# A feed-forward's second projection as seven block products on halves, in a two-block transformer kernel

**Profiler page.** The page is one execution under the profiler, slowest core; times in us unless marked ns, Lnnn a source line. Parts: engine busy times, 40 slices in busy tenths (PEclk is TensorE's granted clock), DMA queues, the critical chain, the costliest instruction groups (busy, mean ns, idle before and its releaser), DMA issues.

```text
span 2806.8 us, 43746 instructions
## 1 busy us (share of the span) xinstructions
PE 2696.0 (96%) x16680; PEld 2364.3 (84%) x16680; DVE 1394.9 (50%) x2066; ACT 979.3 (35%) x1560; POOL 916.5 (33%) x396
## 2 busy tenths in 40 slices
PE   7998899999899999999999999999999999999998
PEld 5787688887699998888999999988987777788887
DVE  5665523324589685434352232597884343523222
ACT  4445423323433333433332232323224343333322
POOL 2211444444334121112444444343221113444444
PEclk9998999999899999989999999999999999999999
DMA  4120222222122111101222222222111012222223
GB/s 150 64 84 28 79 102 91 97 96 90 68 74 91 46 61 50 44 23 46 91 91 91 91 90 90 96 90 76 46 53 55 31 38 74 92 90 98 94 93 112
DMA packets 61792, 215.07 MB, mean 77 GB/s; under 512 B 8144, under 2 KB 8144, under 8 KB 61648
## 3 DMA queue, kind: packets, MB, share of 16 engines
q1 hardware_dynamic: 56192, 198.80, 20.2%
q10 hardware_dynamic: 5024, 12.82, 1.4%
q0 software_dynamic: 432, 1.43, 0.2%
HBM read 210.85 MB, written 2.16 MB: 76 GB/s over the span
## 4 chain that ended last, share of the span: by engine, by line
issue 64%; POOLq 33%; PE 1%; DVE 0%; POOL 0%; DVEq 0%; ACT 0%; ACTq 0%
POOLq L535 32%; POOLq L114 1%; PE ps L593 0%; PE ps L594 0%; PE ps L595 0%; DVE H L1722 0%; POOLq L533 0%; DVEq L1859 0%; POOL wl L534 0%; DVE M L1858 0%; POOL M L540 0%; PE ps L767 0%; POOL arena L545 0%; ACT L1408 0%; PE ps L633 0%
## 5 line engine op out<-in xcount | busy, mean ns | idle before, releaser
L534 POOL TENSOR_TENSOR wl<-stage,wh 128x1024 fp32r<-128x1024 f32 x374 | 907.5, 2427 | 1849.7 <-ACT wh L1125 1846.9
L593 PE MATMUL ps<-Uh,wh 128*128 128x264 f32 (+1 forms) x2640 | 895.6, 339 | 27.3 <-DVE Ul L1725 11.7
L594 PE MATMUL ps<-Ul,wh 128*128 128x264 f32 (+1 forms) x2640 | 864.4, 327 | 0.0
L595 PE MATMUL ps<-Uh,wl 128*128 128x264 f32 (+1 forms) x2640 | 862.6, 327 | 0.0
L1125 ACT ACTIVATE wh<-stage 128x1024 fp32r<-128x1024 f32 x374 | 396.6, 1060 | 1328.0 <-PE ps L595 1324.9
L593 PEld LDWEIGHTS ps<-Uh,wh 128*128 128x128 f32 x2640 | 503.8, 191 | 89.6 <-issue 12.8
L595 PEld LDWEIGHTS ps<-Uh,wl 128*128 128x128 f32 x2640 | 501.8, 190 | 42.7
L594 PEld LDWEIGHTS ps<-Ul,wh 128*128 128x128 f32 x2640 | 503.9, 191 | 40.2 <-issue 2.4
L594 PE MATMUL ps<-HIDl,wh 128*128 128x512 f32 (+1 forms) x1024 | 347.5, 339 | 0.0
L595 PE MATMUL ps<-HIDh,wl 128*128 128x512 f32 (+1 forms) x1024 | 346.3, 338 | 0.0
L593 PE MATMUL ps<-HIDh,wh 128*128 128x512 f32 (+1 forms) x1024 | 346.2, 338 | 0.0
(11 more groups left out here) (327 smaller groups left out, 3547.4 us busy)
## 6 DMA issues: line engine op xcount, KB each, us to landing
stage<-w SPq DMA_DIRECT2D x374, 512.0 KB, 3.4
arena<-bias_rows ACTq DMA_DIRECT2D x16, 448.0 KB, 5.1
arena<-w_mla ACTq DMA_DIRECT2D x8, 384.0 KB, 2.9
H<-xT SPq DMA_DIRECT2D x8, 256.0 KB, 6.4
out<-H ACTq DMA_DIRECT2D x8, 256.0 KB, 2.8
arena<-pT SPq DMA_DIRECT2D x1, 512.0 KB, 8.4
arena<-pairs POOLq DMA_DIRECT2D x1, 512.0 KB, 4.1
arena<-causal POOLq DMA_DIRECT2D x1, 320.0 KB, 3.1
```

Of the source, the lines that this page charges most:

```text
L534: pool.tensor_tensor(wl[:, j, :], stage[:, j, :], wh[:, j, :].bitcast(F32), ALU.subtract).then_inc(w_split, 1)
L593: pe.matmul(dst, w_lead, tok.part(a_lead, h), start=(k == 0), stop=False)
L594: pe.matmul(dst, w_lead, tok.part(a_rest, h), start=False, stop=False)
L595: mm = pe.matmul(dst, w_rest, tok.part(a_lead, h), start=False, stop=(k == len(acts) - 1))
```

**Old kernel.**

| what | value |
|---|---|
| time, median of 3 | 2819.94 us (2808.21 to 2820.07) |
| span of the profiled execution | 2806.8 us |
| TensorE busy | 2696.0 us (96%), 16680 matmuls |
| TensorE weight loads busy | 2364.3 us (84%) |
| VectorE / ScalarE / GpSimd busy | 1394.9 / 979.3 / 916.5 us |
| granted clock in the feed-forwards of the second block | 1.00 |
| DMA | 215.07 MB, 77 GB/s mean |

**Reference program.**

```python
D = 1024; D_FF_2 = 4096          # 528 tokens in layer 0, of which 512 are kept in layer 1
for l in range(2):
    ...
    x = x + mix @ w_out[l]
    h2 = rms_norm(x, norm2_g[l])
    x = x + jnp.square(jax.nn.relu(h2 @ w_ff1[l])) @ w_ff2[l]
return x[:, N_META:]
```

**Modification.** In three of the four groups of the second block's feed-forward (both layers) the second projection, a 1024x1024 matrix times 1024 features by all tokens, is cut in halves in all three of its dimensions, and is made of seven block products instead of eight, in the manner of Strassen and Winograd. VectorE forms four sums of blocks of the activations and, for each pair of output tiles, four sums of weight blocks (`first_sums` has two, `second_sum` and `third_sum` one each); leading parts and rests are then taken of blocks and sums, those of the weights by ScalarE and GpSimd in steps of 512 columns. Seven steps of twelve matmuls make a pair of output tiles; PSUM banks 4 to 7 hold them, and VectorE adds or subtracts each step's bank to `H`, one half of the tokens at a time. The weights of these projections come through a ring of their own, issued by ScalarE. The order of the first projection's tiles is changed to 0, 4, 1, 5, 2, 6, 3, 7 in these groups. The fourth group is as before.

```diff
-N2_CHUNKS = 8 + 24 + 4 + 16 + 12 + 8 + 16 * FF_GROUPS
+N2_FF = 8 * (FF_GROUPS - 1) + 16
+N2_CHUNKS = 8 + 24 + 4 + 16 + 12 + 8 + N2_FF
+
+
+STEPS = 7
+PAIRS = KD // 2
+FF_PAIRS = PAIRS * (FF_GROUPS - 1)
+SPLIT_ORDER = [m + half * PAIRS for m in range(PAIRS) for half in range(2)]
...
+        HALF = T // 2
+        sumh = at("sumh", [4, PAIRS, HALF], col_hid, F32R)
+        suml = at("suml", [4, PAIRS, HALF], col_arena, F32R)
+        sumraw = at("sumraw", [4, PAIRS, HALF], col_arena)
+        col_d = col_arena + KD * T
+        blockh = at("blockh", [3, PAIRS, HALF], col_d, F32R)
+        blockl = at("blockl", [3, PAIRS, HALF], col_d + 3 * PAIRS * HALF, F32R)
+        col_d += 6 * PAIRS * HALF
+        dstage = at("dstage", [2, 4, 512], col_d)
+        col_d += 2 * 4 * 512
+        s3raw = at("s3raw", [512], col_d)
...
+        def step_count(pair, step):
+
+            return STEPS * pair + step + 1
+
+        def step_source(pair, step):
+
+            unit = (0, 2, 0, 1, None, 1, 3)[step]
+            return s3raw[:, :] if unit is None else dstage[:, pair % 2, unit, :]
...
+            def rest_of_chunk(j):
+
+                pool.wait_ge(w_lead_ready, n.next(w_lead_ready))
+                pool.tensor_tensor(wl[:, j, :], stage[:, j, :], wh[:, j, :].bitcast(F32), ALU.subtract).then_inc(w_split, 1)
+                pool.drain().then_inc(stage_free[j], 1)
+
             def rest_of_weights(count):
 
                 with n.loop(count // 2, {w_lead_ready.name: 2}):
                     for j in range(2):
-                        pool.wait_ge(w_lead_ready, n.next(w_lead_ready))
-                        pool.tensor_tensor(wl[:, j, :], stage[:, j, :], wh[:, j, :].bitcast(F32), ALU.subtract).then_inc(w_split, 1)
-                        pool.drain().then_inc(stage_free[j], 1)
+                        rest_of_chunk(j)
+
+            def rest_of_step(pair, step):
+
+                pool.wait_ge(d_lead, step_count(pair, step))
+                pool.tensor_tensor(dl[step][:, :], step_source(pair, step), dh[step][:, :].bitcast(F32), ALU.subtract).then_inc(d_split, 1)
 
             rest_of_weights(ATT_UNITS + KD + 2 + AHEAD)
 
@@ -552,12 +615,22 @@
                 pool.sem_inc(passed, 1)
                 pool.memset(hc[:, :, 0:TAPS - 1], 0.0).then_inc(hc_padded, 1)
 
-                rest_of_weights(N2_CHUNKS)
+                rest_of_weights(N2_CHUNKS - N2_FF)
+                for g in range(FF_GROUPS - 1):
+                    first = FF_PAIRS * layer + PAIRS * g
+                    for u in range(KD):
+                        rest_of_chunk(u % STAGE)
+                        if g == 0 and u > 0:
+                            rest_of_step(first, u - 1)
+                    for p in range(PAIRS - (g == FF_GROUPS - 2)):
+                        for step in range(STEPS):
+                            rest_of_step(first + p + 1, step)
+                rest_of_weights(16)
...
+            def pair_of_tiles(pair, first, tok):
+
+                width = tok.count // 2
+                main, side, other = 4 + pair % 2, 6, 7
+                blocks = ((blockh, blockl, 0), (sumh, suml, 0), (sumh, suml, 1), (blockh, blockl, 1), (sumh, suml, 2),
+                          (blockh, blockl, 2), (sumh, suml, 3))
+                for step, (lead, rest, at_block) in enumerate(blocks):
+                    dst = ps[:, (main, side, main, other, main, side, main)[step], 0:width]
+                    pe.wait_ge(d_split, step_count(pair, step))
+                    if step == 0 and pair - first >= 2:
+                        pe.wait_ge(d_taken, step_count(pair - 2, 6))
+                    if step == 1 and pair > first:
+                        pe.wait_ge(d_taken, step_count(pair - 1, 5))
+                    if step == 2:
+                        pe.wait_ge(d_taken, step_count(pair, 0))
+                    if step == 4:
+                        pe.wait_ge(d_taken, step_count(pair, 2))
+                    if step == 6:
+                        pe.wait_ge(d_taken, step_count(pair, 4))
+                    for k in range(PAIRS):
+                        if pair == first:
+                            if step == 0:
+                                pe.wait_ge(block_ready, 2 * (at["parts"] + k) + 1)
+                            elif step == 3:
+                                pe.wait_ge(block_ready, 2 * (at["parts"] + k) + 2)
+                            elif step in (1, 2, 4):
+                                pe.wait_ge(sums_ready, 3 * (at["parts"] + k) + (1, 2, 3)[(1, 2, 4).index(step)])
+                        w_lead, w_rest = (x[step][:, k * P:(k + 1) * P] for x in (dh, dl))
+                        a_lead, a_rest = (x[:, at_block, k, 0:width] for x in (lead, rest))
+                        onto = step in (2, 4, 5, 6)
+                        pe.matmul(dst, w_lead, a_lead, start=(k == 0 and not onto), stop=False, skip_group_check=onto)
+                        pe.matmul(dst, w_lead, a_rest, start=False, stop=False, skip_group_check=onto)
+                        mm = pe.matmul(dst, w_rest, a_lead, start=False, stop=(k == PAIRS - 1), skip_group_check=onto)
+                    mm.then_inc(d_done, 1)
+
+            def feed_forward_by_halves(acts, tok, layer):
+
+                split_project(acts, tok, 1, ready=u_ready)
+                sums(HID[:, 0, :], tok)
+                split_unit(split_chunk(), acts, tok, halfway=lambda: spread(tok))
+                for g in range(FF_GROUPS - 1):
+                    split_project(acts, tok, KD if g > 0 else KD - 2)
+                    first = FF_PAIRS * layer + PAIRS * g
+                    for p in range(PAIRS):
+                        pair_of_tiles(first + p, first, tok)
+                    at["parts"] += PAIRS
+                split_project(acts, tok, KD)
+                split_project(HIDk, tok, KD, ready=hid_ready)
...
+            def fetch_pair(pair):
+
+                if pair >= 2:
+                    act.wait_ge(d_split, step_count(pair - 2, STEPS - 1))
+                for i in range(2):
+                    act.dma_start(dstage[:, pair % 2, 2 * i:2 * i + 2, :],
+                                  w_down[2 * pair + i].rearrange("p (u n) -> p u n", u=2)).then_inc(d_full[pair % 2], 16)
+
+            def lead_of_step(pair, step):
+
+                if step == 0:
+                    act.wait_ge(d_full[pair % 2], 32 * (pair // 2 + 1))
+                elif step in (1, 2, 5):
+                    act.wait_ge(d_raw, 3 * pair + {1: 1, 2: 2, 5: 3}[step])
+                act.activation(dh[step][:, :], step_source(pair, step), ACT.Copy).then_inc(d_lead, 1)
+
+            def parts_of_hidden(m, k, tok):
+
+                width = tok.count // 2
+                x = relu[:, m // PAIRS, :]
+                act.wait_ge(x_ready, n.next(x_ready))
+                act.activation(tok.of(x), tok.of(x), ACT.Square).then_inc(squared, 1)
+                act.drain()
+                if m < PAIRS:
+                    act.activation(blockh[:, 0, k, 0:width], tok.half(x, 0), ACT.Copy).then_inc(part_lead, 1)
+                    act.wait_ge(sum_raw, n.next(sum_raw))
+                    act.activation(sumh[:, 0, k, 0:width], sumraw[:, 0, k, 0:width], ACT.Copy).then_inc(part_lead, 1)
+                else:
+                    act.activation(blockh[:, 1:3, k, 0:width], tok.two_halves(x), ACT.Copy).then_inc(part_lead, 1)
+                    act.wait_ge(sum_raw, n.next(sum_raw))
+                    act.activation(sumh[:, 1, k, 0:width], sumraw[:, 1, k, 0:width], ACT.Copy).then_inc(part_lead, 1)
+                    act.wait_ge(sum_raw, n.next(sum_raw))
+                    act.activation(sumh[:, 2:4, k, 0:width], sumraw[:, 2:4, k, 0:width], ACT.Copy).then_inc(part_lead, 1)
+
+            def feed_forward_by_halves(tok, layer, summed=None):
+
+                for g in range(FF_GROUPS - 1):
+                    first = FF_PAIRS * layer + PAIRS * g
+                    for u, m in enumerate(SPLIT_ORDER):
+                        used_up()
+                        parts_of_hidden(m, m % PAIRS, tok)
+                        if g == 0 and u > 0:
+                            lead_of_step(first, u - 1)
+                    for pair in range(first, first + PAIRS):
+                        for step in range(STEPS):
+                            act.wait_ge(d_done, step_count(pair, step))
+                            if pair + 1 < FF_PAIRS * (layer + 1):
+                                lead_of_step(pair + 1, step)
+                            if step == 1 and pair + 2 < FF_PAIRS * (layer + 1):
+                                fetch_pair(pair + 2)
...
+            def first_sums(pair):
+
+                u = dstage[:, pair % 2, :, :]
+                dve.wait_ge(d_full[pair % 2], 32 * (pair // 2 + 1))
+                if pair > 0:
+                    dve.wait_ge(d_split, step_count(pair - 1, 4))
+                plus(s3raw[:, :], u[:, 0, :], u[:, 2, :])
+                plus(u[:, 2, :], u[:, 2, :], u[:, 3, :])
```

(167 more changed lines are left out.)

6 lines of the change are left out of this document (4 added, 2 removed), and 2 rows, old and new, of the table LOOPS.

**Effect.** Slower: a run takes 1.4% more time than it did.

| what | before | after |
|---|---|---|
| time, median of 4 runs each | 2820.01 us (2808.21 to 2820.20) | 2856.10 us (2850.93 to 2858.33) |
| ratio after / before | | 1.0135, 95% interval 1.0111 to 1.016 |
| span of the profiled execution | 2806.8 us | 2852.5 us |
| TensorE matmuls, busy | 16680, 2696.0 us | 16968, 2699.3 us |
| VectorE / ScalarE / GpSimd busy | 1394.9 / 979.3 / 916.5 us | 1626.1 / 1060.0 / 1036.3 us |

The kernel became slower by 1.35%. In the two profiled executions all of it lies in the six changed second projections: from the first product matmul of each to the first matmul of the next projection they take 318.7 us after, and 3 x 46.4 + 3 x 44.5 = 272.7 us before. The difference, 46.0 us, is that of the two spans, 45.7 us.

What follows compares the result with a forecast made beforehand. The prediction took TensorE to bound the kernel where the change acts: 32 us of work removed against 43 us added (31 us stalls in pairs, 12 us passages), 11 us slower, giving 2831 us, range 2796 to 2856.

Steps and rivals of the forecast that it cites:

- likeliest direction: Whole kernel: slower by over 0.5%, chance 0.42, against 0.30 for within 0.5% and 0.28 for faster by over 0.5%.
- Work removed: Changed second projections: fewer or narrower TensorE matmuls save 17.3 us in layer 0 and 14.7 in layer 1, together 32 us.
- Stalls in the pairs: Pairs of output tiles: helper operations of 11.3 us in 10.1 us stall TensorE 1.4 us a pair, 22 pairs, 31 us.
- Passages: Six passages from first to second projection: last tile's chain ends after two covering steps, 2 us each, 12 us.
- The other side: VectorE's takes come in time as one pair's lag absorbs queueing; only passages cost 12 us: 2800 us, no separate chance given.

**Why the prediction was wrong.**

The forecast was 2831 us (2796 to 2856), 11 us slower; it came to 2856.1 us against 2820.0, at 1.0135 of the time before. The likeliest direction was right, the size was not, and the time lies just outside the range.

Six second projections are changed, three in each layer. Each is made as four pairs of output tiles; a pair is seven steps of twelve matmuls. A passage is the way from a first projection to the second behind it, and a take is VectorE's addition of a step's PSUM bank to `H`, for which a later step of TensorE waits.

The main cause of the outcome: TensorE, which had no idle moment in these second projections before (272.7 us for six), loses 77.5 us to waits for its helpers and to the slower clock behind them, against 31.5 us of work removed. 42.2 us of it are in the first pair of each projection, with the passage in it, and 35.3 us in the other pairs, where VectorE's weight sums and GpSimd's weight rests wait for one another.

- **Work removed: 32 us predicted, 31.5 measured.** With the weight sums nearly left out a pair of output tiles takes 10.2 us in layer 0 and 9.9 us in layer 1, so a second projection takes 40.8 and 39.6 us against 46.4 and 44.5 before: 3 x 5.6 + 3 x 4.9 = 31.5 us.
- **Stalls in the pairs: 31 us predicted, 35.3 measured.** The prediction said that 8.5 us of GpSimd and 2.8 us of VectorE's sums must pass one after the other in 10.1 us (GpSimd's part is 9.0 us: one of its seven rests takes 1.28 to 1.30 us with VectorE idle), and that a take of VectorE stands behind them. That is what happens, though not evenly: pairs two to four take 216.2 us instead of 180.9, and 31.7 us of the 35.3 are in eight of these eighteen pairs, in each of which TensorE waits 2.3 to 2.5 us for the take; seven of them also have all of the 23.9 us at 1.2 GHz. The sum had 1.4 us for each of 22 pairs and no slow clock, so that its total came near is in part luck. When the sums kept their number and width but read their second input from PSUM, a sum fell from 1264 to 683 ns (with GpSimd idle it takes 0.68 us in the changed kernel too), these pairs to 180.9 us, and the kernel from 1.0135 to 1.0022 of the time before. So it is the mutual waiting, and not the sums' own length, that costs.
- **Passages: 12 us predicted, 42.2 measured. This is the step that failed.** The sum had 2 us for each of the six, as the last tile's chain less two steps of cover. The six first pairs take 102.5 us where six undisturbed pairs take 60.3: 7 us each. The gap itself is 4.5 us in four groups and 5.9 us in two, 29.8 us in all, and behind it TensorE ran at 1.2 GHz: with the weight sums nearly left out, matmuls that kept TensorE busy in the gap held the clock and made the six first pairs 10.8 us shorter. So the gap was put too small, and the clock behind it at nothing. In the gap two pieces were left out. The last tile's first sum is itself an operation with two SBUF inputs, and GpSimd's 2.4 us rest of a ring chunk starts just ahead of it, so it lasts up to 2.45 us instead of 0.43; with that chunk moved behind it each gap was about 2 us shorter. The prediction had used this very effect for the weight sums and not here. And TensorE's third step waits not for the sum it reads alone but also for VectorE's take of the first step, which VectorE's queue holds behind all remaining parts of the tile: it ends 1.6 us after that sum's rest is ready (read from the timeline, not tried by itself). With the last tile's parts and that chunk's rest cut to 8 columns in four of the six projections, on top of the small weight sums, the four first pairs fell from 65.9 to 46.4 us and the kernel from 1.0007 to 0.9977 of the time before.
- **The clock was not reckoned with; it lengthens the pairs, but given back alone it brings next to nothing.** The granted clock fell from 1.00 to between 0.88 and 0.93 in these stretches, 58.0 us at 1.2 GHz in all. In the changed kernel matmuls into an unused bank in the gap left 30.7 us of them and the time as it was (2855.05 us): the first pairs became 6.0 us shorter, the later ones 7.5 us longer. The same matmuls in the kernel with small weight sums took all of its 34.1 us at 1.2 GHz away and 5.4 us off the six projections (ratio 1.0007 to 0.9987, with intervals that overlap). (The Trainium skill's page TensorE: Matmul & The Clock Gate, section Terms, puts the penalty at the throttled time times the share of the clock lost; an estimate by that for the two runs is 13.7 and 17.1 us; the first doesn't bear it out, the second in part.)
- **The other side**, that the lag of one pair absorbs the queueing and only the passages cost, did not come: eight of the eighteen later pairs are stretched from about 10 to between 12.7 and 14.3 us.

The causes are not independent. Moving the ring chunk's split behind the last tile shortened each passage gap by about 2 us, and the second projections as a whole stayed at 319.1 us. Shortening the passages of four projections with the weight sums at full width took 17.4 us from their first pairs and gave 7 us back in the later ones; the kernel then stood at 1.0118 of the time before, with an interval that overlaps the 1.0135 (1.0111 to 1.016) of the changed kernel. What a kernel with all of the work and both causes away would take was not tried; the run that took both away leaves out weight sums, the last tile's sums and a chunk's rest.

**What to carry to other kernels.**

Where TensorE is at 100% and a change takes a tenth of its work by handing sums to helpers, write down for one period, for each helper, its operations in queue order with the engine they must take turns with, and look at what stands in front of the operation that TensorE waits for. Do it for the transition between stages too, where the last tile's whole chain is exposed: here it cost more (42.2 us) than the steady state (35.3 us). And a gap that is shortened by moving a helper's operation later comes back where the next one needs that helper.

**What the hardware showed that was not expected.**

A VectorE operation on 8 columns with two SBUF inputs takes 0.15 to 0.17 us with GpSimd idle. With the weight sums cut to 8 columns, 30 of them started while a GpSimd subtraction ran: all ended 0.02 to 0.03 us behind its end, and so lasted up to 1.24 us. Shortening such an operation doesn't shorten its wait, while moving one input to PSUM does: at 512 columns none of the 88 sums so changed lasted over 0.70 us. And time that the slow clock costs behind a gap need not be time of the kernel: with the clock held, first pairs became 6.0 us shorter and later ones 7.5 us longer. That helpers catch up while TensorE is slow would explain it; no run here shows it.
